# A weight unit stored as four blocks of 128 rows, gathered by one transfer of four pieces per partition

### What does this kernel compute?

```python
hn = rms_norm(hp, norm1_g[l])
bg, cg, xc, q, k, v = project(hn, w_in[l])          # 2048 x 4608
cy = short_conv(pad(cg * xc), conv_w[l])            # 3 taps
ao = attn_prompt(rope(q), rope(k), v, attn_sinks[l])  # window of 128, sinks
hp = hp + merge_groups(bg, cy, ao, ..., w_out[l])   # 2048 x 2048
hn = rms_norm(hp, norm2_g[l])
hp = hp + (silu(hn @ w_gate) * (hn @ w_up)) @ w_down  # 2048 x 5632 twice, 5632 x 2048
y = rms_norm(hp, final_norm_g)
...
```

### Which lines change?

The weights lie in memory as (unit, k, partition, 512 columns) in place of (unit, partition, k, 512 columns). A whole unit is still one transfer of 1 MB to the same buffer, but each partition's 8192 B come as four pieces of 2048 B that lie 256 KB apart. A quarter of a `FINE` unit is now one contiguous block of 256 KB, where it had been 128 rows of 2048 B at a distance of 8192 B.

```diff
                 if n in FINE:
                     for k in range(UK):
-                        sp.dma_start(raw[:, n % RAW, k_part(k)], unit_src(n)[:, k_part(k)]).then_inc(s.part_in[n][k], 16)
+                        sp.dma_start(raw[:, n % RAW, k_part(k)], unit_src(n)[k]).then_inc(s.part_in[n][k], 16)
                 else:
-                    sp.dma_start(raw[:, n % RAW, :], unit_src(n)).then_inc(s.raw_in[n % RAW], 16)
+                    sp.dma_start(raw[:, n % RAW, :].rearrange("p (k c) -> p k c", c=CHUNK),
+                                 unit_src(n).rearrange("k p c -> p k c")).then_inc(s.raw_in[n % RAW], 16)
...
 def units(w):
 
     rows, cols = w.shape
-    w = w.reshape(rows // (UK * P), UK, P, cols // CHUNK, CHUNK).transpose(3, 0, 2, 1, 4)
-    return np.ascontiguousarray(w).reshape(-1, P, UNIT)
+    w = w.reshape(rows // (UK * P), UK, P, cols // CHUNK, CHUNK).transpose(3, 0, 1, 2, 4)
+    return np.ascontiguousarray(w).reshape(-1, UK, P, CHUNK)
...
-    gate, up = (units(a[n][0]).reshape(FF_ROUNDS, 1, KT // UK, P, UNIT) for n in ("w_gate", "w_up"))
-    w_ff = np.concatenate([gate, up], axis=1).reshape(-1, P, UNIT)
+    gate, up = (units(a[n][0]).reshape(FF_ROUNDS, 1, KT // UK, UK, P, CHUNK) for n in ("w_gate", "w_up"))
+    w_ff = np.concatenate([gate, up], axis=1).reshape(-1, UK, P, CHUNK)
```

### What did one profiled run look like?

How to read it: one execution, slowest core, us unless ns; L and a number is a source line. 1 busy time by engine, 2 the same in 40 slices (tenths; PEclk the granted TensorE clock), 3 DMA queues, 4 the chain that set the end, 5 groups by cost and what they waited for, 6 DMA issues and landing times.

```text
span 628.8 us, 8046 instructions; the slowest of 8 cores (623.4 to 628.8 us)
## 1 busy us (share of the span) xinstructions
PE 560.6 (89%) x2450; PEld 323.3 (51%) x2450; DVE 446.4 (71%) x361; ACT 403.0 (64%) x358; POOL 490.2 (78%) x219
## 2 busy tenths in 40 slices
PE   3988898799899998999998899988999999998893
PEld 2654564466466554555554455555554555554452
DVE  3999769979779865666666666566666566666981
ACT  4655678667588856666666666666666666666772
POOL 2865784967797787888888888888889888988760
PEclk9989999999899999999999999999999999999988
DMA  8999999999789999999999999999999999999961
GB/s 222 323 335 304 336 328 339 304 301 280 260 270 339 339 326 343 342 339 339 339 335 343 339 344 329 347 336 341 337 336 348 328 344 337 342 339 324 280 218 34
DMA packets 33044, 197.92 MB, mean 315 GB/s; under 512 B 4012, under 2 KB 4678, under 8 KB 10596
## 3 DMA queue, kind: packets, MB, share of 16 engines
q1 hardware_dynamic: 32408, 195.93, 94.3%
q0 software_dynamic: 368, 1.23, 0.6%
q10 hardware_dynamic: 226, 0.24, 0.1%
HBM read 196.17 MB, written 1.21 MB: 314 GB/s over the span
## 4 chain that ended last, share of the span: by engine, by line
DMA 49%; POOL 13%; PE 12%; ACT 10%; DVE 6%; issue 5%; SPq 3%; ACTq 0%; DVEq 0%; POOLq 0%
DMA raw<-w_ff_in 31%; DMA raw<-w_down_in 13%; POOL w_lo L1127 12%; ACT w_hi L636 8%; DMA raw<-w_in_in 5%; PE bank L417 4%; PE bank L418 4%; PE bank L419 4%; DVE w_lo L853 3%; SPq L384 2%; DVE mo_lo L871 1%; POOL taps L1141 1%; DVE rot L882 1%; DVE w_lo L848 1%; SPq L376 1%
## 5 line engine op out<-in xcount | busy, mean ns | idle before, releaser
L1127 POOL TENSOR_TENSOR w_lo<-raw,w_hi 128x384 fp32r<-128x384 f32 (+1 forms) x184 | 459.1, 2504 | 118.1 <-ACT w_hi L636 100.4
L853 DVE TENSOR_TENSOR w_lo<-raw,w_hi 128x1664 fp32r<-128x1664 f32 x174 | 343.6, 1984 | 153.5 <-ACT w_hi L636 152.2
L636 ACT ACTIVATE w_hi<-raw 128x2048 fp32r<-128x2048 f32 x174 | 332.6, 1916 | 172.5 <-DMA raw<-w_ff_in 94.1
L417 PE MATMUL bank<-w_hi,hn_hi 128*67 128x512 f32 x352 | 139.4, 396 | 9.8 <-DVE w_lo L853 9.5
L418 PE MATMUL bank<-w_lo,hn_hi 128*67 128x512 f32 x352 | 138.5, 394 | 0.0
L419 PE MATMUL bank<-w_hi,hn_lo 128*67 128x512 f32 x352 | 138.1, 392 | 0.0
L417 PE MATMUL bank<-w_hi,x_hi 128*67 128x512 f32 (+1 forms) x160 | 66.4, 415 | 22.5 <-DVE w_lo L853 11.8
L417 PE MATMUL bank<-w_hi,f_hi 128*67 128x512 f32 x176 | 70.6, 401 | 10.8 <-DVE w_lo L853 6.7
L417 PEld LDWEIGHTS bank<-w_hi,hn_hi 128*67 128x67 f32 x352 | 48.3, 137 | 53.4 <-issue 24.2
L418 PE MATMUL bank<-w_lo,f_hi 128*67 128x512 f32 x176 | 69.9, 397 | 0.0
L419 PE MATMUL bank<-w_hi,f_lo 128*67 128x512 f32 x176 | 69.6, 396 | 0.0
(11 more groups left out here) (147 smaller groups left out, 339.5 us busy)
## 6 DMA issues: line engine op xcount, KB each, us to landing
raw<-w_ff_in SPq DMA_DIRECT2D x88, 1024.0 KB, 13.7
raw<-w_in_in SPq DMA_DIRECT2D x35, 1024.0 KB, 14.1
raw<-w_down_in SPq DMA_DIRECT2D x35, 1024.0 KB, 13.8
raw<-w_out_in SPq DMA_DIRECT2D x16, 1024.0 KB, 7.7
raw<-w_down_in SPq DMA_DIRECT2D x36, 256.0 KB, 11.7
x_t<-x_t_in SPq DMA_DIRECT2D x4, 390.0 KB, 10.4
raw<-w_in_in SPq DMA_DIRECT2D x4, 256.0 KB, 7.8
g_fin<-g_fin_in POOLq DMA_DIRECT2D x1, 536.0 KB, 10.6
```

The lines of the kernel that those rows point to most:

```text
L417: mm(out, hi, w[0], start=first and k == 0, stop=False)
L636: act.activation(w_hi[:, n % SPLIT, :], raw[:, n % RAW, :], ACT.Copy).then_inc(s.hi_made, 1)
L853: dve.tensor_tensor(w_lo[:, n % SPLIT, 0:N_DVE], raw[:, n % RAW, 0:N_DVE], w_hi[:, n % SPLIT, 0:N_DVE].bitcast(F32), ALU.subtract).then_in ...
L1127: pool.tensor_tensor(w_lo[:, n % SPLIT, cols], raw[:, n % RAW, cols], w_hi[:, n % SPLIT, cols].bitcast(F32), ALU.subtract).then_inc(s.lo_p ...
```

### How fast was the old version?

| what | value |
|---|---|
| time, median of 3 runs | 632.73 us (632.55 to 634.13) |
| profiled execution, span of the slowest core | 628.8 us (cores: 623.4 to 628.8) |
| PE busy | 560.6 us (89%) |
| POOL, DVE, ACT busy | 490.2, 446.4, 403.0 us |
| DMA | 33044 packets, 197.92 MB, mean 315 GB/s |
| of these packets, under 8 KB | 10596 |
| chain that ended last | DMA 49%, POOL 13%, PE 12%, ACT 10%, DVE 6% |
| transfer of a w_ff unit, issue to landing | 13.7 us (median of 88) |

### What did the forecast say?

The prediction took the weight stream, with DMA engines always busy from 200 to 560 us, to bound the kernel. About 140 exposed units x 0.18 us = 25 us more gave 658 us, range 630 to 686.

### Faster or slower?

Run time went up by 4.7%.

The kernel with the change takes 664.9 us (663.17 to 666.12, 4 runs) against 633.43 us before (median of 4 runs, measured beside it): 1.0469 times as long, interval 1.0435 to 1.0503. That is 31.5 us more, slower as forecast, and the time lies 7 us above the predicted 658.

The account below looks back on a forecast made before the run.

Parts of the forecast that it names:

- The strongest way to the other side: Weight stream: four scattered places keep memory busier, say 345 GB/s, 3.04 us a unit, 626 us in all; faster had chance 0.15.
- What bounds the kernel: From 200 to 560 us only the weight stream sets the pace: DMA busy 1.00, 339 GB/s, 3.09 us per unit.
- The price per unit: Each exposed 1 MB unit, now in 2048 B pieces, was to take 0.18 us more, between 0.10 and 0.35.
- Their cadence: Tail: 36 quarters reach ACT between 582.9 and 610.8 us, read as 3.19 us per unit, possibly hurt by strided source.
- The windows with 283 to 327 GB/s: Tail, 580 to 600 us: three cores' rates read as 3.53, 3.71 and 3.21 us per unit, stalls included.
- The number of exposed units: About 140 units pay: 116 from 200 to 560 us, two dozen before 130 us; the stream has slack between.

### Why was the prediction right, and where its terms were off?

**The main cause.** The kernel is bound by the weight stream, the DMA engines are busy all the time in its long stretch, and a packet costs them about 9 ns beside its bytes, by the medians. In the trace the median packet takes 309 ns for 8192 B, 159 ns for 4096 B and 84 ns for 2048 B. Cutting each partition's 8192 B in four makes four times 84, or 336 ns, out of 309. Some packets take far longer than the median, so the means are 389.7 ns against four times 103.0, or 412 ns. The rate from 200 to 560 us falls from 339 to 320 GB/s on the mean of the cores at an unchanged DMA share, so a 1 MB unit takes 3.28 us in place of 3.10. For the 174 units that were cut this is 0.18 x 174 = 31 us, and 31.5 were measured (633.43 to 664.9 us).

**It is the size of the packets and not their place.** With 2048 B pieces laid side by side (256 B of padding between them) the kernel took 660.5 us, nearly all of the loss. With whole rows of 8192 B spread 128 to 704 KB apart it took 632.75 us, no loss. With two pieces of 4096 B it took 638.08 us at 333 GB/s, between the two. The kernel before took 632.37 us beside these three. The strongest way to the other side had been that scattered places keep the memory busier and the time falls to 626 us; scattering alone moved nothing.

**It isn't the issue.** An issue of the gathering transfer holds SyncE for 0.65 to 1.15 us at the median, by core, where a plain one took 0.33. But SyncE still waited 230 of 360 us for free buffers on the slowest core, its issues are 4% of the chain that ended last (3% before), and the DMA engines were busy all the time (share 0.99 to 1.01), with no gap that an earlier issue could fill. With two pieces of 4096 B an issue took 0.37 us, and the rate fell to 333 GB/s all the same.

**It isn't TensorE's clock.** From 200 to 560 us the granted clock was 1.00 on every core before (2.4 GHz throughout) and 0.93 to 0.99 after. After the change the core at 0.99 moved 321 GB/s and one at 0.93 moved 319; with the small pieces side by side the cores stood at 0.98 to 1.00 and moved 318 to 320.

**What bounds the kernel** was read rightly: the prediction said that the weight stream alone sets the pace, so that any slower transfer passes straight to the end. On one and the same core PE was busy 333 of 360 us before and 321 after, while the DMA engines stayed at 1.00 and 0.99. The chain kept its pattern of transfer, ScalarE's rounding and GpSimd's remainder, with w_ff transfers of 15.2 us at the median where they had taken 13.7.

**The price per unit** was put at 0.18 us more, in a range of 0.10 to 0.35, from the tail, where the last nine units come as four loads of 256 KB each and so had 2048 B packets before the change too. Their cadence gave 0.10 us, and the bytes moved in a 20 us window 0.12, 0.44 and 0.62 us on three cores; 0.18 was chosen between them, and the rates before and after give 0.18. That the value hit is partly luck, as no reading pointed at it. The windows with 283 to 327 GB/s were no measure of the packet's size: their packets have the same median on all three cores, 84 ns, and differ in the mean (98 to 114 ns). The medians in the trace of before held a nearer price: four packets of 84 ns take 27 ns more than one of 309, and eight such on an engine make 0.22 us per unit.

**The number of exposed units** was the term too small. About 140 were counted: 116 from 200 to 560 us and two dozen before 130 us, since the stream seemed to have slack from 130 to 200 us. Averaged over the cores, the 52 units ahead of gate and up lost 5.8 us, 0.11 us each, where two dozen times 0.18, or 4.3 us, had been counted. The 123 whole units behind them lost 24.6 us, 0.20 us each, where 116 times 0.18, or 20.9 us, had been counted. So every stage paid, 30.4 us in the profiled executions for 174 cut units, or 0.175 us each, hence 664.9 and not 658 us.

**The fixed part of a packet.** The Trainium skill, page "DMA: Bandwidth & Descriptors", section "Why small descriptors are slow (HBM only)", tells of a fixed overhead of about three cycles for each packet on a bus inside the DMA engine, with 32 B in each beat. The medians agree that the overhead is fixed for each packet. By the Trainium skill's figure four packets of 2048 B would need 4 x (64 + 3) = 268 cycles and one of 8192 B 259, an estimate of 3.5%; the medians here say 336 against 309 ns, 8.7%, and the measurement decides.

**What stays open.** The records say how long an engine held a packet, and not in which part of it the 9 ns go, nor why some packets take far longer than the median. Whether the 9 ns would show while the DMA engines have idle time wasn't tried.

### What carries over to other kernels?

Where a kernel lives on a stream of weights and the DMA engines are busy the whole time, the contiguous run per partition is worth lengthening: 8192, 4096 and 2048 B gave 339, 333 and 320 GB/s. Where those long rows lie mattered nothing here (632.75 us with rows of 8192 B 128 to 704 KB apart), so a layout may be chosen for its run length first. To price such a change, read the median durations of the packets of each size and their count for each engine, and check that DMA share is near 1.0, before taking a rate from a short tail. Here the medians would have said 0.22 us per unit, and 0.18 were measured; the means of the kernel before (110.7 ns in its quarters, 389.7 in its whole units) would have said 0.42.

### What did the runs show of the hardware that was not expected?

A packet of 4 B takes an engine 9 ns and one of 512 B 27 ns at the median, so the fixed part could be read from the kernel before, without any change.

The price does not look to be in proportion to the packets that are added, though the times don't settle it: going from 8192 to 4096 B took 5.7 us (4 to 12 by the interval), from 4096 to 2048 another 26. The medians rise by 9 ns (309 to 2 x 159) and then by 18 more per 8192 B, a ratio of one to two; the means rise by 4.3 ns (389.7 to 2 x 197.0) and then by 18, and the time per unit by the rates by 0.05 and then 0.14 us. The rest of the packets' time, above the median, shrank at the first step from 81 ns to 76 (2 x 38) per 8192 B, and hid half of it; at the second it stayed at 76. Why isn't known.

SyncE's issue isn't set by the number of pieces alone. The shortest issue of 512 pieces took 0.37 us with the pieces 256 KB apart and 0.54 us with them side by side, but most took longer, with medians by core of 0.65 to 1.15 and 0.60 to 0.90 us. One of 256 pieces took 0.37 us, and one of 128 pieces 0.33 us in the kernel before but 0.65 us when four of them loaded each unit. What holds the longer ones isn't shown. In that last kernel SyncE issued for 327 of 360 us and made 53% of the chain that ended last, and yet it took 665.82 us, about as long as with one gathering transfer.
